# Moving the load of w_cq from the start of the sample stage to behind its fourth state update

**Profile.** How to read it: one execution, slowest core, us unless ns; L and a number is a source line. 1 busy time by engine, 2 the same in 40 slices (tenths; PEclk the granted TensorE clock), 3 DMA queues, 4 the chain that set the end, 5 groups by cost and what they waited for, 6 DMA issues and landing times.

```text
span 2671.2 us, 38394 instructions; the slowest of 8 cores (2652.2 to 2671.2 us)
## 1 busy us (share of the span) xinstructions
PE 2046.2 (77%) x12562; PEld 1098.2 (41%) x12706; DVE 1109.6 (42%) x2618; ACT 929.6 (35%) x2120; POOL 624.5 (23%) x892
## 2 busy tenths in 40 slices
PE   2787774566695999999757878566568779999993
PEld 1454542233342454545334545322234344545441
DVE  1676764447534122130237676643563332030214
ACT  1555542144446211203036464412545350302112
POOL 2322220000004332505122222200000151504233
PEclk9798986768998999999869898786789899999997
DMA  9100017656446131400140000465454540312003
GB/s 222 22 1 1 1 38 131 154 153 204 143 150 95 24 49 15 64 1 16 32 78 1 1 1 1 96 150 162 145 192 153 117 78 1 64 16 48 16 1 127
DMA packets 112619, 198.18 MB, mean 74 GB/s; under 512 B 9094, under 2 KB 63302, under 8 KB 112428
## 3 DMA queue, kind: packets, MB, share of 16 engines
q0 software_dynamic: 41024, 63.74, 15.4%
q1 hardware_dynamic: 69100, 127.79, 15.4%
q10 hardware_dynamic: 2304, 4.20, 0.5%
HBM read 237.54 MB, written 22.04 MB: 97 GB/s over the span
## 4 chain that ended last, share of the span: by engine, by line
PE 59%; DVE 11%; ACT 9%; DMA 9%; issue 8%; POOL 2%; ACTq 1%; SPq 1%; DVEq 0%; POOLq 0%
PE PS L2014 18%; PE PS L1999 16%; PE PS L657 4%; PE PS L1573 3%; PE PS L1591 3%; DVE cacc L827 3%; DMA gvbc<-gm_v_norm_g 2%; PE PS L458 2%; ACT hn L435 2%; DVE hn L448 2%; DMA KV<-ck 2%; PE PS L521 2%; PE PS L511 1%; PE PS L537 1%; PE PS L1687 1%
## 5 line engine op out<-in xcount | busy, mean ns | idle before, releaser
L2014 PE MATMUL PS<-Wdn,aT 128*128 128x512 bf16 (+1 forms) x2128 | 467.9, 379 | 18.6 <-POOL aT L2116 16.5
L2068 DVE TENSOR_TENSOR xP<-PS,xP 128x512 f32<-128x512 f32 x256 | 177.0, 692 | 696.1 <-PE PS L2014 696.1
L1999 PE MATMUL PS<-hfT,Wup 128*128 128x416 bf16 (+1 forms) x2560 | 456.5, 340 | 1.9 <-ACT hfT L465 1.9
L2040 ACT ACTIVATE rl<-PS 128x416 f32<-128x416 f32 (+1 forms) x320 | 164.5, 514 | 632.4 <-PE PS L1999 629.0
L1999 PEld LDWEIGHTS PS<-hfT,Wup 128*128 128x128 bf16 x2560 | 249.6, 98 | 198.2 <-issue 8.6
L2014 PEld LDWEIGHTS PS<-Wdn,aT 128*128 128x128 bf16 (+1 forms) x2176 | 210.7, 97 | 275.0 <-issue 21.1
L2116 POOL TENSOR_TENSOR aT<-rl 128x416 bf16<-128x416 f32 (+1 forms) x320 | 280.0, 876 | 153.7 <-ACT rl L2040 153.3
L458 PE MATMUL PS<-identb,hn 128*128 128x128 bf16 (+1 forms) x848 | 96.5, 247 | 257.3 <-DVE hn L448 81.0
L448 DVE SCALAR_TENSOR_TENSOR hn<-xP,nst,gbc 128x1024 bf16<-128x1024 f32 x96 | 133.4, 1390 | 151.4 <-POOL nst L443 151.0
L458 PEld LDWEIGHTS PS<-identb,hn 128*128 128x128 bf16 (+1 forms) x848 | 61.6, 108 | 302.3 <-issue 297.9
L440 POOL TENSOR_SCALAR nst<-nst 128x1 f32<-128x1 f32 (+1 forms) x123 | 31.1, 253 | 537.8 <-ACT hn L435 462.0
(11 more groups left out here) (308 smaller groups left out, 2815.2 us busy)
## 6 DMA issues: line engine op xcount, KB each, us to landing
KV<-ck SPq DMA_DIRECT2D x32, 1024.0 KB, 7.6
KV<-cv SPq DMA_DIRECT2D x32, 1024.0 KB, 5.4
qb<-hqd SPq DMA_DIRECT2D x32, 512.0 KB, 5.3
Wup<-w_up POOLq DMA_DIRECT2D x16, 1024.0 KB, 11.6
Wdn<-w_down POOLq DMA_DIRECT2D x16, 1024.0 KB, 21.3
Win<-w_in POOLq DMA_DIRECT2D x16, 514.0 KB, 24.0
xP<-xp SPq DMA_DIRECT2D x4, 2048.0 KB, 43.8
y_p<-yo SPq DMA_DIRECT2D x16, 512.0 KB, 2.6
```

The source lines that it names most:

```text
L1999: ins = e.matmul(ps[:, 0:t1 - t0], lhsT=Wup[:, c % 3, kk, fc * 128:(fc + 1) * 128], rhs=hfT[:, kk, t0:t1], start=kk == 0, stop=kk == 7)
L2014: ins = e.matmul(ps[0:rows, :], lhsT=aT[:, fc, j * 128:j * 128 + rows], rhs=Wdn[:, (2 * fq + fc // 4) % 3, fc % 4, hf * 512:(hf + 1) * 512 ...
L2040: e.activation(out=rl[:, q % 2, 0:t1 - t0], in_=PS[:, i % 6, 0:t1 - t0], func=AF.Relu).then_inc(s_ff[i % 6], 1)
L2068: e.tensor_tensor(out=xv, in0=PS[0:ffn_rows(j), i % 6, :], in1=xv, op=ALU.add).then_inc(s_ff[i % 6], 1)
```

**Old kernel.**

| what | value |
|---|---|
| time, median of 3 runs | 2670.96 us |
| lowest of the 3 | 2667.31 us |
| profiled execution, time | 2672.75 us |
| profiled execution, span of the slowest core | 2671.2 us |
| PE busy | 2046.2 us (77%) |
| DVE busy | 1109.6 us (42%) |
| ACT busy | 929.6 us (35%) |
| POOL busy | 624.5 us (23%) |
| chain that ended last, PE | 59% |
| chain that ended last, DMA | 9% |

**Task.**

```python
for l in range(2):
    mk, mv = mem_kv(mem_prompt, norm_mem_g[l], w_ck[l], w_cv[l])   # rmsnorm(mem) @ w_ck, @ w_cv
    # mixer, prompt (2048 tokens) and samples (one token each):
    #   samples: C_new = decay * C + (input gate * k) v^T,  C is [16, 4, 128, 128] f32 on a core
    x = x + concat(gated_mlp, mlstm) @ w_out[l]
    hq = rmsnorm(x, norm_xa_g[l]) @ w_cq[l]                        # cross attention
    x = x + softmax(hq @ mk^T / 16) @ mv @ w_co[l]
    x = x + relu(rmsnorm(x) @ w_up[l])**2 @ w_down[l]
return rmsnorm(x), mk, mv, states
```

**Patch.** In GpSimd's program of the sample stage, the wait on the mixer's stores and the load of w_cq move behind the two small operations for the row norm of v, and a wait for the DVE step cu3, the update of the fourth pair of samples, is put before the load.

```diff
         def pool_smp(e, l):
-            e.wait_ge(s_mst, 64 * (l + 1))
-            e.dma_start(out=Wcq[:], in_=I["w_cq"][l].rearrange("(k p) n -> p k n", p=128)).then_inc(s_wcq, 16)
             e.wait_ge(SDVE.sem, SDVE.at(l, "par"))
             ...
             SPOOL.inc(e.tensor_tensor(out=gs[:, 1:2], in0=gs[:, 1:2], in1=mhalf[:, 0:1], op=ALU.pow), l, "vrs")
+            e.wait_ge(s_mst, 64 * (l + 1))
+            e.wait_ge(SDVE.sem, SDVE.at(l, "cu3"))
+            e.dma_start(out=Wcq[:], in_=I["w_cq"][l].rearrange("(k p) n -> p k n", p=128)).then_inc(s_wcq, 16)
             e.wait_ge(SDVE.sem, SDVE.at(l, "hss"))
```

**Effect.** Run time stayed within half a per cent, up by 0.26%.

| | before | after |
|---|---|---|
| time, median of 17 runs each | 2671.88 us | 2677.57 us |
| ratio, 95% interval | | 1.0026, 1.0014 to 1.0038 |
| span of the profiled execution, slowest core | 2671.2 us | 2671.3 us |

The kernel is slower by 0.26%, some 7 us: beyond its interval, and within 2%.

The account below looks back on a forecast made before the run. It took the two sample stages, some 85 us each, as chains of waits mostly through DMA. Per layer 12 us won and 9 us lost: 2 x (12 - 9) = 6 us off, 2665 us, range 2645 to 2684 us.

Parts of the forecast that it names:

- the waits at the stage's beginning: Sample stages, under the load of w_cq: 9.91 and 14.77 us in the first layer, 12.02 and 12.52 us in the second.
- 12 were counted: First layer, start of the sample stage: two waits shrink from 24.7 to some 4 us, 12 of the 20 us counted.
- 5 were counted for the landing of a store to mk_o: Second layer, start of the sample stage: of the 12.02 us wait on this landing, 5 us would be won.
- The first state store of the second layer: Second layer's sample stage: this store would shrink from 12.52 to 5.67 us without the load, 6.9 us won.
- PE's own work in this stretch: Start of the sample stage: PE still has the projections and the samples' products to do, so only part is won.
- I take 9 us in each layer: From cu3 on: the moved load meets two stores and the last load, about 18 us, and slows them by 9 us.
- even sharing: From cu3 on: load and state stream share the DMA engines evenly, transfers slow to 0.67/0.5, 6 us more.
- stores that double: From cu3 on: contended stores double, 18 us more in each layer against 12 won, kernel 2683 us; no chance of its own.
- the load would land in time for the attention: After the move: the load has some 45 us until the attention reads it, so its landing should hold nothing up.

**Why the prediction was wrong.**

It forecast 2665 us, 6 us faster; the kernel is some 7 us slower (ratio 1.0026, interval 1.0014 to 1.0038), at 2677.57 us, which lies within the stated range. The main cause: the load of w_cq was moved from a stretch where other work hid part of it to one where nothing does, the serial chain of state stores and loads (SP waits for a store before it issues the load into its tile and the next store), and there it held one store in each layer for nearly its whole flight: 19.07 and 15.09 us in place of some 5.7.

In what follows, the first half of a sample stage runs from its start to the issue of the first state store, and the second half from there to the start of the last state update; the times of halves are means over the eight cores of one profiled execution.

- That the waits at the stage's beginning were the load's doing was right. The first half fell from 35.5 to 24.2 us in the first layer, 11.3 us where 12 were counted, and from 27.6 to 21.6 us in the second, 6.0 where 5 were counted for the landing of a store to mk_o. The first state store of the second layer was counted at 6.9 us; with the load issued behind the last state load that layer's second half took 30.2 us, so before's 34.3 us held 4.1 us to win.
- That only a part of the waits would be won was right: they were 24.7 us in the first layer, and 11.3 us came back. The reason given, PE's own work in this stretch, is open. PE is busy for 18.47 of the 22.86 us that the first half takes on core 0 after the change, but the chain of waits stands on PE for 3.4 us of it and on DVE for 10.0 us. So the 12 us are in part luck.
- The step that failed is the price of the second half, "I take 9 us in each layer", the middle between even sharing (6 us) and stores that double (18 us), with no row for the choice. With the load moved behind the whole stream of states the second half took 29.1 and 30.2 us; under the load it took 41.9 and 43.4 us. The price is 12.8 and 13.2 us, some 8 us more in sum. It is close to the time that the load needs of all 16 DMA engines by an estimate from its packets, 13.8 and 12.8 us. With it the sum of the cores' means is 12.8 + 13.2 - 11.3 - 0.2 - 6.0 - 4.1 = 4.4 us slower, where the forecast was 6 us faster; the 0.2 us are the difference of the first layer's second half, 29.3 us before. The rest of the 7 us was not traced.
- The shape was wrong too. Even sharing did not happen: in the first half of the load's flight, 475 to 485 us, its queue held 84.2% of the engines' time, the stream's 7.0%. And the stores did not double one by one: the one issued beside the load took 3.4 times as long (19.07 against 5.67 us), and the next took 5.67 us, because the load was over.
- That the load would land in time for the attention was right: it was issued at 473.37 us, took 19.4 us and was first read at 533.5 us.

Two runs bear the cause out from both sides. With a second load of w_cq added at the new place, and the first left at the old, the kernel took 2696.16 us, 1.0104 times before (1.0088 to 1.0120): the cost alone. With the load issued behind the last state load it took 2653.89 to 2660.34 us (four values of two timings, mean 2656.6), against a mean of 2668.8 us for before in the same timings: the gain without the cost, 12 us, with a 95% interval of about 8 to 16 us by the spread of these values. The halves had fallen by 21.7 us in sum there, and the mean of the eight cores' spans by 16.4 us, so a part of that gain does not reach the slowest core, and a part is not explained. With the load in quarters, one in flight at a time from the new place, the kernel took 0.9981 times before (0.9969 to 0.9992).

**What to carry to other kernels.**

Moving a large load off one wait puts it on another, and its price there depends on what the stretch has beside it. Where stores and loads stand one behind the other with a wait between them, and nothing else is left to do, count the time that the load needs of the DMA engines, and not half of the chain's: here 13.8 and 12.8 us by the estimate, and 12.8 and 13.2 us were paid. That is one load in one kernel; other sizes were not tried. Before moving a load, find a stretch that has other work for as long as the load is in flight. Here that was behind the last state load: the stage had 20.6 us to go from its last update before, and 21.1 and 20.8 us with the load put there, though the load held the last store for 17.93 us. Where a background load must stand over a chain of transfers, issue it in pieces that wait for each other: the quarters cost the second halves 4.3 and 7.8 us, though the last of them came mostly too late to cost anything there.

**What the runs showed of the hardware.**

- Two queues did not share the engines evenly at first. After the load of w_cq was queued, the state stream's queue had 7.0% of the engines' time from 475 to 485 us, against 84.2% for the load's. From 485 to 491 us it had more (packets, MB, share):

```profile
q0 software_dynamic: 475, 0.96, 85.9%
q1 hardware_dynamic: 590, 0.30, 22.9%
```

- With the load cut by columns into four pieces that were all issued at once, its packets were 512 B in place of 2 KB, and the kernel took 1.0026 times before, as with the load in one piece. From 478 to 488 us the load had 1856 packets to the stream's 331; from 488 to 496 us the queues stood so:

```profile
q0 software_dynamic: 1561, 0.79, 73.7%
q1 hardware_dynamic: 1550, 0.78, 49.7%
```

- In these later stretches the packets stand near one for one, whatever their length, 475 to 590 and 1561 to 1550, so that the stream's share is larger beside short packets (49.7% against 22.9%). The Trainium skill, page "DMA: Bandwidth & Descriptors", section "Queues, rings and completion order", says that each engine takes turns between the queues it has work for, a packet of several descriptors at a time. The later stretches could be read so; the first ones (539 to 244 packets, and 1856 to 331 with the short packets) could not by the counts alone. What kept the stream's queue back in those first microseconds no run here settles.
- Which transfer was issued first mattered. In the first layer after the change, the third state store was issued 0.8 and 0.9 us before the load of w_cq on two cores; there it took 6.0 and 5.9 us, and the fourth 18.3 and 18.1 us. On the other six cores it was issued 0.6 to 2.4 us after the load and took 18.2 to 22.1 us.
- A load's own time to landing tells little of what it costs: the same 2 MB tile landed in 36.5 us at the old place, where by the halves of both layers it cost 21.7 us, and in 19.4 us at the new one, where it cost 26.1 us (each against the kernel with the load behind the last state load).
